# All projections of a decoder step as plain float32 products

### Which function is being tuned?

```python
h = rmsnorm(x, norm1_g) * (1 + sc1) + sh1
u_in, gate_c, gate_b, q, k, v, g_conv, g_attn = split_projection(h @ w_in)
conv_y, conv_state = short_conv(gate_c * u_in, conv_w, conv_past)
y_conv = (gate_b * conv_y) @ w_conv_out
...   # rope; dilated attention in three groups of heads
y_attn = attn_o @ w_attn_out
mixed = (sigmoid(g_conv) * y_conv + sigmoid(g_attn) * y_attn) @ w_o
x = x + gt1 * mixed
h2 = rmsnorm(x, norm2_g) * (1 + sc2) + sh2
x = x + gt2 * hier_moe(h2, ...)      # 16 experts, two for each token
```

### What was edited?

Each tile becomes one float32 matmul on the raw weight piece and the unsplit activation. The splits of weights and activations, their tiles and their semaphores go; h is made into one tile `hx`, even blocks by ScalarE and odd ones by VectorE. The raw pieces get a ring of eight, a slot coming free when TensorE has finished with the piece that was in it; TensorE waits for the transfer itself. The loop over the branch pieces takes two columns of blocks (eight pieces) at a time, and starts when all of `yb` and the sample part of `oT` are there. The loads of cache blocks for the sample attention are issued one piece later.

```diff
 RING = 4
-LEAD = 3
+SLOTS = 8
...
-    hHi = keep("hHi", [P, KC, NT], F32R)
-    hraw = Region(keep.at)("hraw", [P, KC, NT])
-    hLo = keep("hLo", [P, KC, NT], F32R)
-    wraw = keep("wraw", [P, RING, KC, P])
-    whi = keep("whi", [P, RING, KC, P], F32R)
-    wlo = keep("wlo", [P, RING, KC, P], F32R)
+    hx = keep("hx", [P, KC, NT])
+    wraw = keep("wraw", [P, SLOTS, KC, P])
...
-                sp.wait_ge(lo_done, m - RING + 1)
-                sp.dma_start(wraw[:, m % RING], piece_source(m)).then_inc(raw_in[m % RING], 16)
+                if m >= SLOTS:
+                    sp.wait_ge(grp, 2 * (m - SLOTS + 1))
+                sp.dma_start(wraw[:, m % SLOTS], piece_source(m)).then_inc(raw_in[m % SLOTS], 16)
...
                     if fresh:
-                        pe.wait_ge(hlo_done, k + 1)
+                        pe.wait_ge(hsam_done, k // 4 + 1)
+                        pe.wait_ge((h_act, h_dve)[k % 2], k // 2 + 1)
...
-                    for n, (w, x) in enumerate(((whi, xhi), (wlo, xhi), (whi, xlo))):
-                        mm = pe.matmul(psum[:, t, 0:HALF], w[:, slot, k, :], x[:, k, cols],
-                                       start=(k == 0 and n == 0), stop=(k == k_n - 1 and n == 2))
+                    mm = pe.matmul(psum[:, t, 0:HALF], wraw[:, slot, k, :], x[:, k, cols], start=(k == 0),
+                                   stop=(k == k_n - 1))
...
-            pe.wait_ge(yo_lo, KC)
-            with pe.Fori(0, KC) as f:
-                for j in range(RING):
-                    pe.wait_ge(lo_done, 4 * f + (C0 + j + 1))
-                    if j == 2:
-                        pe.wait_ge(yo_lo, KC + 1)
+            pe.wait_ge(yb_done, 2 * KC)
+            pe.wait_ge(so_ev, 4)
+            with pe.Fori(0, KC // 2) as f2:
+                for e in range(2 * RING):
+                    m, j = C0 + e, e % RING
+                    pe.wait_ge(raw_in[m % SLOTS], 16 * f2 + 16 * (m // SLOTS + 1))
...
-            def split_hi(m, slot, count, pe_groups):
-
-                act.wait_ge(raw_in[slot], count)
-                if pe_groups is not None:
-                    act.wait_ge(grp, pe_groups)
-                act.activation(whi[:, slot], wraw[:, slot], ACT.Copy).then_inc(hi_done, 1)
...
-            def split_lo(slot, count):
-
-                dve.wait_ge(hi_done, count)
-                dve.tensor_tensor(wlo[:, slot], wraw[:, slot], whi[:, slot].bitcast(F32), ALU.subtract)\
-                   .then_inc(lo_done, 1)
```

More of the change, by code:

```diff
@@ L143, in _build @@
     yb = keep("yb", [P, KC, NT])
-    hHi = keep("hHi", [P, KC, NT], F32R)
-    hraw = Region(keep.at)("hraw", [P, KC, NT])
-    hLo = keep("hLo", [P, KC, NT], F32R)
-    wraw = keep("wraw", [P, RING, KC, P])
-    whi = keep("whi", [P, RING, KC, P], F32R)
-    wlo = keep("wlo", [P, RING, KC, P], F32R)
+    hx = keep("hx", [P, KC, NT])
+    keep.at = oT_at + 3 * KC * DE * 4 + (TILES + 1) * D * 4
+    wraw = keep("wraw", [P, SLOTS, KC, P])
+    keep.at = oT_at + (AC + 3 * KC) * NT * 4 + 3 * RING * KC * P * 4
     c_region = keep.at
@@ L224, in _build @@
     zrow = Region(top - 2048 - 64)("zrow", [P, D // 2])
[L225 to L231, removed]
+    x2_at = c_region + KC * NT * 4
+    r = Region(x2_at + KC * NT * 4)
     assert r.at >= x2_at + TILES * D * 4
@@ L243, in _build @@
     h2_at = r.at
-    mixHi = r("mixHi", [P, KC, NT], F32R)
+    mix = r("mix", [P, KC, NT])
     op = r("op", [P, 2, NT])
@@ L406, in piece_source, with branch_source @@
         return wo[:, :, P * (m - D0):P * (m - D0) + P]
-    def branch_source(j, cols):
-        if j == 0:
-            return wco[:, :, cols], wraw[:, 0]
+    def branch_source(m):
+        f, j = divmod(m - C0, 4)
+        cols = slice(P * f, P * f + P)
         if j == 2:
-            return wao[:, :, cols], wraw[:, 2, 0:AC]
-        return (wgc if j == 1 else wga)[:, :, cols], wraw[:, j]
+            return wao[:, :, cols], wraw[:, m % SLOTS, 0:AC]
+        return (wco, wgc, None, wga)[j][:, :, cols], wraw[:, m % SLOTS]
     mod_rows = nc.dram_tensor("mod_rows", [9, 3, D], F32, kind="Internal").ap()
@@ L480, in unit_index @@
     def unit_index(w):
-        m = DEC_G0 // 2 + 5 if w < 2 else (DEC_G0 + unit_end(w - 2)) // 2 + 7
+        m = DEC_G0 // 2 + 6 if w < 2 else (DEC_G0 + unit_end(w - 2)) // 2 + 8
         return min(m, C0 + RING - 1)
@@ L513, in _build @@
         hsam_done = sem("hsam_done")
-        raw_in = [sem(f"raw_in{k}") for k in range(RING)]
+        raw_in = [sem(f"raw_in{k}") for k in range(SLOTS)]
         silu_done = sem("silu_done")
@@ L527, in _build @@
         rec_done = sem("rec_done")
-        hraw_done = sem("hraw_done")
-        hhi_done = sem("hhi_done")
-        hlo_done = sem("hlo_done")
+        h_act = sem("h_act")
+        h_dve = sem("h_dve")
         dve_local = sem("dve_local")
-        hi_done = sem("hi_done")
-        lo_done = sem("lo_done")
         grp = sem("grp")
@@ L579, in _build @@
         lt_ev = sem("lt_ev")
-        yo_hi = sem("yo_hi")
-        yo_lo = sem("yo_lo")
         g_m1 = sem("g_m1")
         g_m2 = sem("g_m2")
-        g_mx = sem("g_mx")
-        g_hi = sem("g_hi")
-        g_lo = sem("g_lo")
+        mix_done = sem("mix_done")
         xr_in = sem("xr_in")
@@ L745, in _ @@
             for m in range(C0, C0 + RING):
-                sp.wait_ge(lo_done, m - RING + 1)
-                src, dst = branch_source(m - C0, slice(0, P))
-                sp.dma_start(dst, src).then_inc(raw_in[m % RING], 16)
+                sp.wait_ge(grp, 2 * (m - SLOTS + 1))
+                src, dst = branch_source(m)
+                sp.dma_start(dst, src).then_inc(raw_in[m % SLOTS], 16)
                 cache_units(m)
@@ L756, in shift_v3 @@
                     .then_inc(shift_out, 16)
-            with sp.Fori(0, KC - 1) as f:
-                for j in range(RING):
[L760 to L763, removed]
+            for m in range(C0 + RING, D0):
+                f, j = divmod(m - C0 - RING, RING)
+                shift_v3(slice(f, f + 1), j)
+                sp.wait_ge(grp, 2 * (m - SLOTS + 1))
+                src, dst = branch_source(m)
+                sp.dma_start(dst, src).then_inc(raw_in[m % SLOTS], 16)
             for m in range(D0, N_P):
-                sp.wait_ge(lo_done, m - RING + 1)
-                sp.dma_start(wraw[:, m % RING], piece_source(m)).then_inc(raw_in[m % RING], 16)
+                sp.wait_ge(grp, 2 * (m - SLOTS + 1))
+                sp.dma_start(wraw[:, m % SLOTS], piece_source(m)).then_inc(raw_in[m % SLOTS], 16)
                 if m == D0 + RING - 1:
@@ L773, in _ @@
                 if m == D0 + RING + 1:
-                    sp.wait_ge(g_lo, 2 * KC)
+                    sp.wait_ge(mix_done, 2 * KC)
                     sp.wait_ge(prow_out, 48)
@@ L919, in _, with project @@
                 first_modulation(i)
-            def project(m, slot, xhi, xlo, t, k_n=KC, free=None, fresh=False, mixed=False):
+            def project(slot, x, t, k_n=KC, free=None, fresh=False, mixed=False):
                 if free is not None:
@@ L927, in project @@
                     if fresh:
-                        pe.wait_ge(hlo_done, k + 1)
+                        pe.wait_ge(hsam_done, k // 4 + 1)
+                        pe.wait_ge((h_act, h_dve)[k % 2], k // 2 + 1)
                     if mixed:
-                        pe.wait_ge(g_lo, 2 * k + t + 1)
-                    for n, (w, x) in enumerate(((whi, xhi), (wlo, xhi), (whi, xlo))):
-                        mm = pe.matmul(psum[:, t, 0:HALF], w[:, slot, k, :], x[:, k, cols],
-                                       start=(k == 0 and n == 0), stop=(k == k_n - 1 and n == 2))
+                        pe.wait_ge(mix_done, 2 * k + t + 1)
+                    mm = pe.matmul(psum[:, t, 0:HALF], wraw[:, slot, k, :], x[:, k, cols], start=(k == 0),
+                                   stop=(k == k_n - 1))
                 mm.then_inc(grp, 1)
@@ L1116, in _ @@
                 if t == 0:
-                    pe.wait_ge(lo_done, m + 1)
-                project(m, m % RING, hHi, hLo, t, free=m if m >= 1 else None, fresh=G == 0)
+                    pe.wait_ge(raw_in[m % SLOTS], 16 * (m // SLOTS + 1))
+                project(m % SLOTS, hx, t, free=m if m >= 1 else None, fresh=G == 0)
             for i in range(2 * C0 - DEC_G0, len(dec_slots)):
@@ L1128, in _ @@
             pe.wait_ge(bank_free[1], C0)
-            pe.wait_ge(yo_lo, KC)
-            with pe.Fori(0, KC) as f:
-                for j in range(RING):
-                    pe.wait_ge(lo_done, 4 * f + (C0 + j + 1))
-                    if j == 2:
-                        pe.wait_ge(yo_lo, KC + 1)
-                    xhi, xlo = ((ybHi, ybLo), (hHi, hLo), (oHi, oLo), (hHi, hLo))[j]
+            pe.wait_ge(yb_done, 2 * KC)
[4 more added lines that the diff above has]
+                    pe.wait_ge(raw_in[m % SLOTS], 16 * f2 + 16 * (m // SLOTS + 1))
                     for t in range(2):
```

(72 more changed lines are left out.)

### What does the profiler show before the change?

One profiled execution on the slowest core, in us unless ns is written; L12 is line 12 of the kernel. 1 busy time (PEld: TensorE's weight loads), 2 busy tenths in 40 slices (PEclk: granted clock), 3 DMA queues, 4 the chain that ended last, 5 costly groups with the idle time before them and its releaser, 6 DMA issues. The chain is left out here.

```text
span 1173.1 us, 28971 instructions
## 1 busy us (share of the span) xinstructions
PE 1099.9 (94%) x12074; PEld 921.6 (79%) x12074; DVE 554.4 (47%) x1231; ACT 359.4 (31%) x655; POOL 224.4 (19%) x329
## 2 busy tenths in 40 slices
PE   4898999999999999999989999998999699999986
PEld 3797989999999998998659999998955366666642
DVE  1743655565555655454244344444583233323336
ACT  5422333333333333232125444442331111111112
POOL 0343444345442200000000000000014111111121
PEclk9998999999999999999998999999999799999996
DMA  9999988878955679755988887649669799999986
GB/s 308 359 373 367 327 285 284 303 256 271 334 173 192 236 270 373 252 178 192 335 306 311 270 297 277 218 115 316 244 268 366 281 417 421 421 422 422 421 316 169
DMA packets 169651, 350.39 MB, mean 299 GB/s; under 512 B 16462, under 2 KB 121118, under 8 KB 155025
## 3 DMA queue, kind: packets, MB, share of 16 engines
q1 hardware_dynamic: 152113, 324.91, 75.3%
q0 software_dynamic: 7808, 16.10, 4.5%
q10 hardware_dynamic: 9648, 8.21, 2.4%
HBM read 322.06 MB, written 115.20 MB: 373 GB/s over the span
## 5 line engine op out<-in xcount | busy, mean ns | idle before, releaser
L932 PE MATMUL psum<-hHi,whi 128*128 128x272 f32 x1216 | 359.0, 295 | 3.0 <-DVE hLo L1700 2.2
L932 PE MATMUL psum<-hLo,whi 128*128 128x272 f32 x1216 | 351.6, 289 | 0.0
L932 PE MATMUL psum<-hHi,wlo 128*128 128x272 f32 x1216 | 349.9, 288 | 0.0
L932 PEld LDWEIGHTS psum<-hHi,whi 128*128 128x128 f32 x1216 | 229.4, 189 | 15.8 <-issue 10.0
L932 PEld LDWEIGHTS psum<-hHi,wlo 128*128 128x128 f32 x1216 | 229.4, 189 | 0.0
L932 PEld LDWEIGHTS psum<-hLo,whi 128*128 128x128 f32 x1216 | 228.7, 188 | 0.0
L1652 DVE TENSOR_TENSOR wlo<-wraw,whi 128x1024 fp32r<-128x1024 f32 x100 | 132.6, 1329 | 79.4 <-ACT whi L1388 78.8
L1282 PE MATMUL psum<-e,xs 128*32 128x256 f32 x3072 | 168.8, 379 | 0.4 <-issue 0.4
L1282 PEld LDWEIGHTS psum<-e,xs 128*32 128x32 f32 x3072 | 102.2, 110 | 63.9 <-issue 0.8
L2408 POOL DMA_INDIRECT xg<-x_tok,piece x45 | 42.9, 953 | 433.5 <-DVE piece L2160 254.2
L1388 ACT ACTIVATE whi<-wraw 128x1024 fp32r<-128x1024 f32 x100 | 104.8, 1052 | 32.1 <-PE psum L932 20.0
(11 more groups left out here) (363 smaller groups left out, 1640.1 us busy)
## 6 DMA issues: line engine op xcount, KB each, us to landing
e<-in_w_dram SPq DMA_DIRECT2D x96, 1024.0 KB, 13.4
wraw<-in_w_in_dram SPq DMA_DIRECT2D x76, 512.0 KB, 6.0
out_dram<-in_cache_k_dram SPq DMA_DIRECT2D x32, 1022.0 KB, 9.7
out_dram<-in_cache_v_dram SPq DMA_DIRECT2D x32, 1022.0 KB, 8.0
adar<-in_w_ada_dram SPq DMA_DIRECT2D x36, 512.0 KB, 6.9
kvr<-in_cache_k_dram SPq DMA_DIRECT2D x8, 2048.0 KB, 9.3
kvr<-in_cache_v_dram SPq DMA_DIRECT2D x8, 2048.0 KB, 7.6
out_dram<-in_cache_k_dram SPq DMA_DIRECT2D x8, 1016.0 KB, 7.2
```

Of the source, the lines that this page charges most:

```text
L932: mm = pe.matmul(psum[:, t, 0:HALF], w[:, slot, k, :], x[:, k, cols], start=(k == 0 and n == 0), stop=(k == k_n - 1 and n == 2))
```

### What were the times without the change?

| | |
|---|---|
| time, median of 3 | 1175.85 us (1172.92 to 1179.66) |
| profiled execution | 1174.93 us, span 1173.1 us |
| TensorE matmul (PE) busy | 1099.9 us, 94% |
| weight load (PEld) busy | 921.6 us, 79% |
| VectorE, ScalarE, GpSimd busy | 554.4, 359.4, 224.4 us |
| PE busy from 640 to 780 us (branch projections) | 140.00 of 140.00 us |
| DMA | 350.39 MB in packets, mean 299 GB/s |
| mean granted clock | 0.979 |

### What happened to the run time?

New time over old: 1.0935, so slower.

The changed kernel takes 1285.68 us (median of 10 runs, 1283.06 to 1289.95) against 1175.96 us for the kernel before (median of 10 runs): ratio 1.0935, 95% interval 1.0915 to 1.0955. It is about 110 us slower. The profiled execution has a span of 1282.6 us, 109.5 us more than before.

A forecast was written before the change was run, and what follows sets the result against it. TensorE was taken to bound the kernel where the change acts. Dearer products, 118 to 134 us, less about 5 us of waits: 1175.85 + 121 = about 1296 us, nearer 1292 at the lower price; predicted 1292, range 1275 to 1308.

The forecast's parts named there:

- TensorE is the limit, and the splits run beside it: Branch projections: one unbroken run of matmuls, 3.0 us lost to waits; removing ScalarE copies and VectorE subtractions returns almost nothing.
- A plain product is two records on TensorE, and its price goes by its columns: Projection tiles: 512 columns recur every 0.86 us, so 272 cost 0.457 us, against 0.38 us for three fp32r passes.
- The upper estimate: Projection tile price scaled from the expert matmuls: 0.44 us for 256 columns, or 0.467 us for 272.
- the lower price: Each of 1,536 projection products becomes 0.077 us dearer, 118 us in all; the higher price is 0.087 us, 134 us.
- Some 5 us are given back: Start and joint before the branch projections: about 5 us of waits for splits go, a rough estimate from 3.0 us.
- No new wait on DMA: Raw weight pieces: the ring of eight covers more lead, transfers spread over a longer stage, so no new wait expected.

### Why was the prediction right, and where two of its terms missed?

The forecast was 1292 us, from 1275 to 1308; the time was 1285.68 us. The main cause of the loss is the one it named: one plain float32 product of 272 columns on a 128 x 128 weight tile costs TensorE more than three fp32r passes, 0.460 us against 0.380 us, read from the branch stage, where TensorE is never idle (206.0 and 170.1 us for 448 products). There are 1,536 products: 123 us. With that product alone put into the kernel before, and all its splits and rings kept, the kernel took 1281.72 us, 105.6 us more, where the whole change costs 110 us. The price and the limit were right; two smaller terms were not, and that they had opposite signs is luck.

- *TensorE is the limit, and the splits run beside it.* Right. In the stage of q, k, v and the convolution VectorE had 220.1 us of work instead of 309.0 us and ScalarE 120.7 instead of 182.3 us, and the stage still grew by 70.6 us. The rest of the change gave back little, 1.6 us of it at the start: with the loads of cache blocks put back where they were, the changed kernel took 1273.44 us, 8.3 us under the kernel with the product alone.
- *A plain product is two records on TensorE, and its price goes by its columns: 0.86 us for 512 columns gives 0.457 us for 272.* Right: 0.460 us. The 0.86 us were read from the distance behind a product with a 96 x 128 weight; the one behind it, with a 128 x 128 weight, shows the same 0.86 us (from 1161.94 to 1162.80 us). With each product cut into two of 136 columns, so that the columns stay and the weight loads double, a record took 0.1161 us instead of 0.230 us and the kernel 1294.73 us. In the branch stage of the changed kernel the granted clock was 1.00, which is 2.4 GHz. At that clock 0.460 us are 1,104 cycles, 4.06 for a column; an fp32r pass takes 0.380 / 3 = 0.127 us, 304 cycles, 1.12 for a column. So three passes at about one cycle beat one product at four. The Trainium skill, page "FP8 and Floating Point Precision", section "TensorE Precision Notes", states that true FP32 makes four passes through the array, high and low parts multiplied crosswise; this trace agrees, with 4.06 cycles per column. The three fp32r passes left out the fourth of these, low by low.
- *The upper estimate, 0.467 us, from the expert matmuls.* Too high by 0.007 us: their records are of 32-column weight tiles, four abreast, and the full tile of 512 columns was the better row to scale. Why they cost a little more for a column was not tested. The sum itself slips too: at the lower price its own terms, 118 us less 5, give 1289 us, and at the middle of both prices 1297 us, so 1292 us is a value between them.
- *Some 5 us are given back, at the start and at the joint before the branch projections, where splits were waited for.* Wrong in size, because it looked only at waits ahead of the projection products, 3.0 us, and put all other waits of TensorE at nothing. At 123 us of price the kernel with the product alone should have grown by 123 us and grew by 105.6, with every split still in place. In the stage of q, k, v and the convolution TensorE's idle time fell from 19.4 to 9.8 us, and in the output projection from 3.2 us to none: waits for a modulation weight (5.5 us), for softmax rows (2.4 us) and ahead of the transposes of the output projection (3.2 us) were covered by the longer products. The low clock after the first of these went with it: the 64 products behind it took 3.64 us before and 1.96 us then.
- *No new wait on DMA.* Wrong. The forecast went by the lead of the ring and the longer stage, and gave no term to the loads of cache blocks, which the change issues one piece later in the queue. One of them now stands behind a weight piece whose slot comes free only when TensorE wants the block, and TensorE waits 9.24 us for it, with a lower clock just after. With only this undone the kernel took 1273.44 instead of 1285.68 us. So the measured loss is 123 us of price, less 17 that the longer products covered, less 8.3 from the rest of the change, plus 12.2 from the later loads. The forecast had only 5 us against the price and nothing for the later loads; its misses of about +12 us in one direction and 20 us in the other partly cancel, and it came closer than its terms.

After those 9.24 us of idle time the window from 620 to 630 us has a mean granted clock of 0.70 and the next 10 us have 0.79, and 16 products that took 1.92 us at full clock took 3.64 us. The Trainium skill, page "TensorE: Matmul & The Clock Gate", Part 1, describes two clock levels, 1.2 and 2.4 GHz, the lower one after idle time. The trace agrees, with 3.64 against 1.92 us.

What stays open: of the 17 us that the longer products covered, 12.8 us are idle time and by estimate 1.8 us the low clock behind waits; some 2 us were not traced.

### What carries over to other kernels?

Before float32 splits are replaced by a plain product, count cycles per column on TensorE and not instructions: here one plain product costs four cycles a column and an fp32r pass 1.12, so three passes win as long as the splits hide on idle engines. Read the price from the distance between starts of the same kind of product in the trace, scaled by columns from a full tile. And when a change moves a transfer in its queue, look for what it now stands behind: the one-piece delay cost 12 us of the 110. And where the limiting engine also waits, look at what a longer job on it will cover: here 123 us of price became 105.6 us.

### What did the runs show of the hardware that was not expected?

With each plain product cut into two of 136 columns, a record recurs every 0.116 us, each with a load record of a 128 x 128 weight that lasts 0.19 us; successive loads thus overlap. An fp32r pass of 272 columns recurs every 0.127 us. At the granted clock of 1.00, so 2.4 GHz, these are 279 and 304 cycles. So a load with every record does not by itself hold records 0.127 us apart; why the fp32r pass takes 0.01 us longer is not shown.

A single wait of TensorE cost more than its own length: in the kernel before, 5.50 us for a modulation weight were followed by 64 products in 3.64 us, with a granted clock of 0.54; where longer products covered the wait they took 1.96 us at 1.00.
